# Early issue of the SSD output weights, and the FFN norm inside the merge projection, in a hybrid decoder layer

## The chip, the cores and the metric

The program runs on the 8 cores of one Trainium2 chip. Each core takes one prompt of 2048 tokens and 16 of the 128 sample tokens; no data passes between cores, and every core reads all weights for itself. The metric is the device time of the slowest core in microseconds.

## The reference

One layer: `x += W_merge(g_A*y_A + g_B*y_B + g_C*y_C)`, then `x += SwiGLU(RMSNorm(x))`, then a final RMSNorm. All three branches read the same RMSNorm(x) through one matrix `w_in`: A is a gated short convolution, B a Mamba-2 SSD (32 heads of 64, state 128, chunks of 128 tokens), C an attention into 256 memory tokens. What matters here is the end of branch B and what follows:

```python
y_b = group_rmsnorm(y_ssd, ssm_norm_w, SSM_GROUPS) @ w_ssm_out
merged = g_a * y_a + g_b * y_b + g_c * y_c          # g_* = sigmoid of columns of xn @ w_in
xp = xp + merged @ w_merge_o
xp = xp + swiglu(rmsnorm(xp, norm_ffn_w), w_gate, w_up, w_down)
```

D is 1024, the SSD's inner width 2048, the FFN's 2816. Weights are float32 in memory.

## The kernel before

A core works through four prompt tiles of 512 tokens (`tile(ti, last)`) and then the sample tokens. Within a tile: norm and transpose of x into G1, branch A, branch C, branch B, merge projection, FFN norm and transpose, FFN, final norm and store. Branch B is: the z gate (4 slabs of w_in), dt, the x/B/C blocks (24 of 128 columns, in 6 slabs), the chunked scan (4 chunks x 4 groups, software-pipelined in 14 steps), and the output stage, in which eight blocks of 128 columns are each 16 matmuls with w_ssm_out (into `ps`) and 8 matmuls with the gate columns of w_in, a sigmoid on ScalarE, a product and an addition on VectorE into `mT`. The merge projection is 64 matmuls (2 column halves x 4 row blocks x 8), the FFN 22 blocks of 8 gate and 8 up matmuls, then the down projection.

Every engine runs its own instructions in program order. A small scheduler (`Sched`) inserts a semaphore wait for each dependence: a reader waits for the last writer of each key, a writer for the last writer and all readers.

All weights pass through one ring in SBUF, `WRb`, of 16 pages; a page holds 1024 bf16 numbers in each of the 128 partitions. `wload` takes the next pages, and its DMA, which also converts float32 to bf16, is issued from the queue of POOL (GpSimd). A slab of w_ssm_out, w_merge_o or of the x/B/C columns takes four pages, a gate block or an FFN gate or up block one page, a down slab six. The slabs of the output stage are called y0 to y3 below, its gate blocks g0 to g7. The keys decide what a load waits for:

```python
for p in range(start, start + npg):
    if p in page_owner:
        prev.add(page_owner[p])
    page_owner[p] = ser
S.add("pool", ..., writes=[("wl", ser)] + [("wl", q) for q in prev], slot=("w", start))
```

A load writes its own key and the key of each slab whose pages it takes, even where it takes one page of four. The ring's places follow from the order of the loads alone. In tile 1, for example, g4 and g5 lie on pages of y0, y3 on y0 and g0, g1; in tile 0 y3 lies on g0, g1 and y1; in tile 2 y2 lies on y0, and g4 follows y2 on the same old slab. In the FFN the blocks 4 to 7 lie on the two merge slabs.

In the scan POOL also computes: for each of 16 groups of heads `S2` gives it three products (`sB` = D*x, `xddg`, the decay of `Sf`), 48 in a tile. The loads of the output stage stand in program order after the scan, so on POOL's queue after these 48. In the last tile the final state is transposed by TensorE and stored through two buffers (`ostg`) between the scan and the output stage.

`norm_transpose` takes the four row blocks in phases: four squares with their sums (ScalarE), four small operations (VectorE), four Ln and four Exp (ScalarE), then for each block the scaling (VectorE, L373), 8 transposes (TensorE, L347) and a copy into G1 (ScalarE or VectorE, in turn).

Of the kernel before, what the change touches and what calls it, by code (L numbers as in the profile page):

```python
# [7 lines left out]
BF16 = mybir.dt.bfloat16  # L8
AF = mybir.ActivationFunctionType
ALU = mybir.AluOpType  # L10
AX = mybir.AxisListType.X

D = 1024
# [5 lines left out]
EPS = 1e-6  # L19
C_SCB, C_SCC, C_SCX, C_Z, C_XBC, C_DT, C_Q, C_G = 0, 1024, 2048, 3072, 5120, 8192, 8224, 9248  # L20
# [146 lines left out]
def build(with_sample=True, dbg=None, ntiles=NT, branches='ACB', stop=0):  # L167
# [13 lines left out]
    w_in = din("w_in", [D, INC])  # L181
    w_sc_out = din("w_sc_out", [D, D])
    w_ssm_out = din("w_ssm_out", [2048, D])
# [3 lines left out]
    w_merge_o = din("w_merge_o", [D, D])  # L187
# [3 lines left out]
    nrm_bc = din("nrm_bc", [128, 4, D])  # L191
# [35 lines left out]
    X = sb("X", [128, 4, D])  # L227
    MG = sb("MG", [128, 8, T])
    G1 = sb("G1", [128, 8, T], BF16)
# [8 lines left out]
    nrm = sb("nrm", [128, D])  # L238
# [6 lines left out]
    cstb = sb("cstb", [128, 5, 128], BF16)  # L245
    abc = sb("abc", [128, 32])
    xnb = [sb("xnb0", [128, D], BF16)] * 2
    junk = sb("junk", [128, D], BF16)
    stat = sb("stat", [128, 64])
# [12 lines left out]
    ostg = [sb("ostg%d" % i, [128, D]) for i in range(2)]  # L262
# [24 lines left out]
    PS = [E(nc.psum_tensor("ps%d" % i, [128, 512], F32)) for i in range(8)]  # L287

    ident_b = cstb[:, 0, :]
# [13 lines left out]
    def nb():  # L303
        i = cnt["ps"] % 8
        cnt["ps"] += 1
        return i
# [5 lines left out]
    def ev_eng():  # L312
        cnt["rr"] += 1
        return "act" if cnt["rr"] % 2 else "dve"

    def dma_in(dst, src, wkey):
        S.add("sp", lambda g: g.dma_start(out=dst, in_=src), writes=[wkey], slot=mslot())
# [4 lines left out]
    def wload(Wap, r0, kch, c0, ncols):  # L322
        n = kch * ncols
        npg = (n + PAGE - 1) // PAGE
        start = cnt["w"]
        if start + npg > NPAGE:
            start = 0
        cnt["w"] = (start + npg) % NPAGE
        cnt["wser"] = cnt.get("wser", 0) + 1
        ser = cnt["wser"]  # L330
        prev = set()
# [4 lines that stand above are left out]
        dst = WRb[:, start * PAGE:start * PAGE + n].rearrange("p (k c) -> p k c", k=kch)  # L336
        src = Wap[r0:r0 + kch * 128, c0:c0 + ncols].rearrange("(k p) c -> p k c", p=128)
        S.add("pool", lambda g: g.dma_start(out=dst, in_=src), writes=[("wl", ser)] + [("wl", q) for q in prev], slot=("w", start))  # L338
        return dst, ("wl", ser)
# [6 lines left out]
    def tr(out, in_, idn, reads, pskey):  # L346
        S.add("pe", lambda g: g.transpose(out, in_, idn), reads=reads, writes=[pskey])  # L347

    def act(out, in_, func, reads, writes, bias=None, scale=1.0, accum=None):
        kw = {}  # L350
        if bias is not None:
            kw["bias"] = bias
        if accum is not None:
            kw["accum_out"] = accum
        S.add("act", lambda g: g.activation(out=out, in_=in_, func=func, scale=scale, **kw), reads=reads, writes=writes)  # L355
# [4 lines left out]
    def ts(eng, out, in0, s1, s2, op0, op1, reads, writes):  # L360
        if op1 is None:
            S.add(eng, lambda g: g.tensor_scalar(out=out, in0=in0, scalar1=s1, scalar2=None, op0=op0), reads=reads, writes=writes)  # L362
        else:
            S.add(eng, lambda g: g.tensor_scalar(out=out, in0=in0, scalar1=s1, scalar2=s2, op0=op0, op1=op1), reads=reads, writes=writes)  # L364

    def cp(eng, out, in_, reads, writes):
        if eng == "act":
            act(out, in_, AF.Copy, reads, writes)
        else:
            S.add(eng, lambda g: g.tensor_copy(out, in_), reads=reads, writes=writes)  # L370

    def stt(out, in0, scalar, in1, op0, op1, reads, writes):
        S.add("dve", lambda g: g.scalar_tensor_tensor(out=out, in0=in0, scalar=scalar, in1=in1, op0=op0, op1=op1), reads=reads, writes=writes)  # L373
# [31 lines left out]
    def norm_transpose(src3, P, nsub, wrow, dstT, tag, Tn):  # L405
        dma_in(nrm[:], nrm_bc[:, wrow, :], "nrm")
        xn2 = [(xnb[0], ("xnb", 0)), (ostg[1][:].bitcast(BF16)[:, 0:D], ("ostg", 1))]
        for j in range(nsub):
            act(junk[0:P, :], src3[0:P, j, :], AF.Square, [(tag, j)], ["junk", ("nst", j)], accum=stat[0:P, 48 + j:49 + j])
        for j in range(nsub):  # L410
            ts("dve", stat[0:P, 52 + j:53 + j], stat[0:P, 48 + j:49 + j], 1.0 / D, EPS, ALU.mult, ALU.add, [("nst", j)], [("nst", j)])
        for j in range(nsub):
            act(stat[0:P, 52 + j:53 + j], stat[0:P, 52 + j:53 + j], AF.Ln, [("nst", j)], [("nst", j)])
        for j in range(nsub):
            act(stat[0:P, 52 + j:53 + j], stat[0:P, 52 + j:53 + j], AF.Exp, [("nst", j)], [("nst", j)], scale=-0.5)
        for j in range(nsub):
            xn, xkey = xn2[j % 2]
            stt(xn[0:P, :], src3[0:P, j, :], stat[0:P, 52 + j:53 + j], nrm[0:P, :], ALU.mult, ALU.mult,
                [(tag, j), ("nst", j), "nrm"], [xkey])
            b = nb()  # L420
            pT = PS[b][:].bitcast(BF16)
            for k in range(8):
                tr(pT[:, k * P:(k + 1) * P] if P == 128 else pT[:, k * 128:k * 128 + P], xn[0:P, k * 128:(k + 1) * 128], ident_b[0:P, 0:P],
                   [xkey, "cstb"], ("ps", b))
            if P == 128:
                cp(ev_eng(), dstT[:, :, j * 128:(j + 1) * 128], pT[:, 0:1024].rearrange("p (k t) -> p k t", k=8),
                   [("ps", b)], [("G1", "all")])
            else:
                cp(ev_eng(), dstT[:, :, 0:P], fap(pT[:, 0:1], [[128, 8], [1, P]]), [("ps", b)], [("G1", "all")])
# [30 lines left out]
    for which, Wm, outd in (("k", w_mem_k, pmk), ("v", w_mem_v, pmv)):  # L460
        if which not in KVW:
            continue
        for cbk in range(KVN):
            if "W" in PARTS:
                slab, wk = wload(Wm, 0, 8, cbk * 512, 512)
            else:
                slab, wk = WRb[:, 0:4096].rearrange("p (k c) -> p k c", k=8), ("wl", 0)
            for mc in range(KVM):
                b = nb()
# [21 lines left out]
            if which == "k" and "K" in PARTS:  # L491
                for bb in range(4):
                    b = nb()
# [7 lines left out]
    def tile(ti, last):  # L501
        Tn = T
        P = 128
        NS = 4
# [123 lines left out]
        def branchB():  # L628
            for cbk in range(4):
                slab, wk = wload(w_in, 0, 8, C_Z + cbk * 512, 512)  # L630
                for j in range(NS):
                    b = nb()
# [4 lines left out]
            for j in range(NS):  # L637
                b = nb()
# [53 lines left out]
            pq[-2][1]()  # L692
            pq[-1][1]()
            xsk = [("xs", c) for c in range(16)]
            st4 = junk[:].bitcast(F32)
            eac4 = st4[:, 0:256].rearrange("p (j c) -> p j c", j=4)
            dsd4 = st4[:, 256:384].rearrange("p (j c) -> p j c", j=4)
# [126 lines left out]
                return (G2 if k < 8 else G3)[:, k % 8, 0:Tn]  # L824
            S.add("dve", lambda g: g.memset(stat[:, 20:21], 0.0), writes=["HBphase2", "HBphase1"] + xsk + [("zs", j, c) for j in range(4) for c in range(4)])
            for blk2 in range(4):
                slab, wk = wload(w_ssm_out, 0, 16, blk2 * 256, 256)
                for bb in range(2):
                    blk = blk2 * 2 + bb
                    b = nb()  # L830
                    for k in range(16):
                        mm(PS[b][:, 0:Tn], slab[:, k, bb * 128:(bb + 1) * 128], ynT(k), k == 0, k == 15,
                           [wk, ("G2", k % 8) if k < 8 else ("G3", k % 8)], ("ps", b))
                    slg, wkg = wload(w_in, 0, 8, C_G + 1024 + blk * 128, 128)
                    bg = nb()
                    for k in range(8):
                        mm(PS[bg][:, 0:Tn], slg[:, k, 0:128], G1[:, k, 0:Tn], k == 0, k == 7, [wkg] + xk, ("ps", bg))
                    i = blk % 2
                    act(sA[i][:, 0:Tn], PS[bg][:, 0:Tn], AF.Sigmoid, [("ps", bg)], [("sA", i)])
                    tt("dve", sB[i][:, 0:Tn], sA[i][:, 0:Tn], PS[b][:, 0:Tn], ALU.mult, [("sA", i), ("ps", b)], [("sB", i)])  # L840
                    tt("dve", mT_v[:, blk, 0:Tn], MG[:, blk, 0:Tn], sB[i][:, 0:Tn], ALU.add,
                       [("sB", i), ("MG", blk), "HBphase2"], [("mT", blk)])
# [7 lines left out]
        if branches != 'ACB':  # L850
            return
        mtk = [("mT", c) for c in range(8)]
        for cbk in range(2):
            slab, wk = wload(w_merge_o, 0, 8, cbk * 512, 512)
            for j in range(NS):
                b = nb()
                for k in range(8):
                    mm(PS[b][:, :], mT_v[:, k, j * 128:(j + 1) * 128], slab[:, k, :], k == 0, k == 7, [wk] + mtk, ("ps", b))
                tt("dve", X[:, j, cbk * 512:(cbk + 1) * 512], X[:, j, cbk * 512:(cbk + 1) * 512], PS[b][:, :], ALU.add,
                   [("X", j), ("ps", b)], [("X", j)])  # L860
        norm_transpose(X, 128, NS, 1, G1, "X", Tn)
        for fb in range(22):
            slg, wkg = wload(w_gate, 0, 8, fb * 128, 128)
            slu, wku = wload(w_up, 0, 8, fb * 128, 128)
# [431 lines left out]
```

How the kernel before makes its waits and increments, by code:

```python
        def run(e, eng):  # L120
            water = {}
            for op in self.by_eng[e]:
                need = {}
                for o in op.deps:
                    k = o.sem.num
                    if water.get(k, 0) >= o.val:
                        continue
                    if k not in need or need[k][1] < o.val:
                        need[k] = (o.sem, o.val)
                for k, (s, v) in need.items():
                    eng.wait_ge(s, v)
                    water[k] = v
                ins = op.fn(eng)
                if op.is_dma:
                    ins.then_inc(op.sem, 16)
                elif op.signal:
                    ins.then_inc(op.sem, 1)
            if e == "sp":
                for s, cnt in self.slot_count.items():
                    eng.wait_ge(ssem[s], 16 * cnt)
```

## Time and profile before

| | us |
|---|---|
| two runs | 3813.16 and 3894.2, median 3853.68 |
| the profiled execution | 3821.16 |
| its span, core 7 (the slowest; the eight lie between 3738.7 and 3819.6) | 3819.6 |
| busy in it: TensorE, VectorE, ScalarE, POOL | 2263.8, 1229.7, 959.2, 770.2 |

The rows further down come from this execution, core 7. Times are microseconds from the span's start; the scans of the four tiles begin shortly before 381, 1129, 1853 and 2580. A line number is that of the helper that records the instruction: L344 is a matmul, L338 a weight load, L355 an activation, L358 a product or sum of two tensors. The tile names (out<-in) tell the instructions apart.

### The profile page before, as it was taken

To read this page: it belongs to the slowest core of one execution; us is meant where nothing else is said; L and a number is where in the kernel's file an instruction comes from. 1 tells how busy PE (TensorE), PEld (TensorE's weight loads), DVE (VectorE), ACT (ScalarE), POOL (GpSimd) and SP (SyncE) were. 2 spreads that over 40 slices of the span, in tenths; PEclk is the share of its full clock that TensorE was granted. 3 is DMA by queue.
4 is the path that set the end of the run, shared out by engine and by line. 5 is a ranking of instruction groups with operands and counts; after the bars stand their busy time and mean duration, and the time that the engine had idled before them with its cause. 6 is when DMAs were issued, how large, how long until landed. Compare 5 with 4: busy or idle time off the path is not lost.

```text
span 3819.6 us, 39632 instructions; the slowest of 8 cores (3738.7 to 3819.6 us)
## 1 busy us (share of the span) xinstructions
PE 2263.8 (59%) x11878; PEld 1046.0 (27%) x11878; DVE 1229.7 (32%) x2656; ACT 959.2 (25%) x2088; POOL 770.2 (20%) x759
## 2 busy tenths in 40 slices
PE   5778457757784678679547858784477312232112
PEld 2333223323332233234223323332233210120011
DVE  2124542122245321323552122245321114346610
ACT  2134431022344210234441111344311103310000
POOL 1211221312113222211231312112213010013310
PEclk8889668979886789789768879896688655555555
DMA  8973037979620489987008999640389596665498
GB/s 148 111 91 59 1 44 89 113 121 132 85 36 1 50 96 137 129 96 111 1 10 94 106 147 103 89 67 1 49 97 118 107 167 203 159 132 154 137 155 132
DMA packets 615311, 370.48 MB, mean 97 GB/s; under 512 B 394768, under 2 KB 586768, under 8 KB 615088
## 3 DMA queue, kind: packets, MB, share of 16 engines
q0 software_dynamic: 584752, 286.10, 61.2%
q1 hardware_dynamic: 30352, 81.85, 6.6%
q8 instruction: 101, 1.65, 0.2%
q14 instruction: 106, 0.87, 0.1%
HBM read 608.44 MB, written 29.14 MB: 167 GB/s over the span
## 4 chain that ended last, share of the span: by engine, by line
DMA 34%; PE 31%; DVE 13%; issue 11%; ACT 7%; POOL 3%; DVEq 1%; SPq 0%; ACTq 0%; POOLq 0%
PE ps L344 30%; DMA WRb<-w_in 13%; DMA WRb<-w_ffn_gate 6%; DMA WRb<-w_ffn_down 5%; DMA WRb<-w_ffn_up 4%; DVE MG L358 3%; DVE sA L358 2%; POOL HB L358 2%; PE ps L347 2%; DMA WRb<-w_ssm_out 1%; POOL WRb L338 1%; ACT sB L355 1%; DVE acs L1080 1%; DMA ostg<-st_sconv 1%; ACT Sf L355 1%
## 5 line engine op out<-in xcount | busy, mean ns | idle before, releaser
L344 PE MATMUL ps<-G,WRb 128*128 128x512 bf16 (+2 forms) x6432 | 1245.9, 349 | 388.0 <-DMA WRb<-w_in 163.8
L344 PEld LDWEIGHTS ps<-G,WRb 128*128 128x128 bf16 x6432 | 541.7, 102 | 1048.4 <-issue 552.5
L338 POOL DMA_DIRECT2D WRb<-w_in x269 | 235.8, 885 | 1461.1 <-PE ps L344 833.7
L355 ACT ACTIVATE sA<-ps 128x512 f32<-128x512 f32 (+1 forms) x294 | 142.7, 486 | 889.5 <-PE ps L344 850.2
L344 PE MATMUL ps<-WRb,HB 128*128 128x512 bf16 x960 | 228.6, 403 | 50.2 <-DMA WRb<-w_ffn_down 36.5
L355 ACT ACT_TABLE_LOAD x56 | 71.8, 1283 | 409.6 <-DVE eac L364 228.9
L358 DVE TENSOR_TENSOR HB<-sA,ps 128x512 bf16<-128x512 f32 x88 | 60.5, 688 | 350.3 <-PE ps L344 339.2
L358 POOL TENSOR_TENSOR sB<-HB,hp 128x512 f32<-128x512 bf16 x64 | 66.6, 1041 | 519.1 <-ACT sB L355 410.9
L347 PE MATMUL ps<-cstb,ynb 128*128 128x128 bf16 x256 | 35.1, 286 | 215.4 <-ACT ynb L355 158.9
L355 ACT ACTIVATE junk<-X 128x1024 bf16<-128x1024 f32 (+1 forms) x53 | 56.0, 1056 | 371.7 <-DVE X L358 294.2
L344 PEld LDWEIGHTS ps<-WRb,HB 128*128 128x128 bf16 x960 | 97.7, 103 | 181.1 <-issue 82.3
L358 DVE TENSOR_TENSOR sB<-sA,ps 128x512 f32<-128x512 f32 (+1 forms) x80 | 46.7, 584 | 306.8 <-ACT sA L355 279.1
L347 PE MATMUL ps<-cstb,xnb 128*128 128x128 bf16 (+1 forms) x152 | 17.9, 292 | 208.8 <-DVE xnb L373 208.8
L344 PE MATMUL ps<-WRb,G 128*128 128x512 bf16 (+3 forms) x728 | 136.6, 348 | 7.0 <-DMA WRb<-w_merge_o 5.9
L358 DVE TENSOR_TENSOR X<-X,ps 128x512 f32<-128x512 f32 (+1 forms) x68 | 46.7, 687 | 276.0 <-PE ps L344 276.0
L358 DVE TENSOR_TENSOR MG<-HB,ps 128x1024 f32<-128x1024 f32 (+1 forms) x48 | 75.7, 1577 | 168.7 <-POOL HB L358 78.4
L338 POOL DMA_DIRECT2D WRb<-w_ffn_up x94 | 85.6, 911 | 207.4 <-DMA WRb<-w_ffn_gate 194.2
L344 PE MATMUL ps<-X,cstf 16*128 16x512 f32 x64 | 62.3, 1103 | 106.8 <-DVE MG L358 106.8
L344 PE MATMUL ps<-xb,dg 128*128 128x512 bf16 x384 | 102.2, 389 | 26.3 <-DVE xb L370 18.6
L338 POOL DMA_DIRECT2D WRb<-w_ffn_gate x94 | 85.5, 909 | 135.3 <-PE ps L344 79.3
L362 DVE TENSOR_SCALAR dg<-cstb,cw 128x128 bf16<-128x128 bf16 x384 | 100.1, 261 | 32.4 <-DVE dg L362 2.0
L358 POOL TENSOR_TENSOR HB<-HB,MG 128x2048 f32<-128x2048 f32 x16 | 71.7, 4484 | 170.4 <-DVE MG L358 170.4
(183 smaller groups left out, 2982.6 us busy)
## 6 DMA issues: line engine op xcount, KB each, us to landing
WRb<-w_in POOLq DMA_DIRECT2D x72, 1024.0 KB, 13.0
WRb<-w_in POOLq DMA_DIRECT2D x192, 256.0 KB, 9.5
WRb<-w_ffn_down POOLq DMA_DIRECT2D x20, 1408.0 KB, 12.6
WRb<-w_ffn_gate POOLq DMA_DIRECT2D x88, 256.0 KB, 15.6
WRb<-w_ffn_up POOLq DMA_DIRECT2D x88, 256.0 KB, 16.2
WRb<-w_ssm_out POOLq DMA_DIRECT2D x20, 1024.0 KB, 11.2
HB<-cache_k SPq DMA_DIRECT2D x16, 1024.0 KB, 6.5
HB<-cache_v SPq DMA_DIRECT2D x16, 1024.0 KB, 8.8
```

Of the source, the lines that this page charges most:

```text
L338: S.add("pool", lambda g: g.dma_start(out=dst, in_=src), writes=[("wl", ser)] + [("wl", q) for q in prev], slot=("w", start))
L344: S.add("pe", lambda g: g.matmul(out, lhsT, rhs, start=start, stop=stop), reads=reads, writes=[pskey])
L347: S.add("pe", lambda g: g.transpose(out, in_, idn), reads=reads, writes=[pskey])
L355: S.add("act", lambda g: g.activation(out=out, in_=in_, func=func, scale=scale, **kw), reads=reads, writes=writes)
L358: S.add(eng, lambda g: g.tensor_tensor(out=out, in0=in0, in1=in1, op=op), reads=reads, writes=writes)
L362: S.add(eng, lambda g: g.tensor_scalar(out=out, in0=in0, scalar1=s1, scalar2=None, op0=op0), reads=reads, writes=writes)
L1080: S.add("dve", lambda g: g.tensor_reduce(out=ssc, in_=prod.rearrange("p (a d) -> p a d", d=256), op=ALU.add, axis=AX), reads=["prod"], wri ...
```

## The change

Two edits, both in `tile`. First, six loads of the output stage (y0, g0, g1, y1, g2, g3) are issued before the scan instead of after it; the output stage takes them from `ypre`. Their order among the loads is the same, and so is every place in the ring. Second, the merge projection loads both slabs at once and goes by row block (both column halves of one block, then the next); the norm of a row block follows directly behind its two additions, and its transposes and copy stand in program order behind the next block's matmuls. The DMA of the norm weights moves ahead of the merge. The call of `norm_transpose` there is gone.

```diff
             xsk = [("xs", c) for c in range(16)]
+            ypre = {}
+            for blk2 in range(2):
+                ypre[("y", blk2)] = wload(w_ssm_out, 0, 16, blk2 * 256, 256)
+                for bb in range(2):
+                    ypre[("g", blk2 * 2 + bb)] = wload(w_in, 0, 8, C_G + 1024 + (blk2 * 2 + bb) * 128, 128)
...
             for blk2 in range(4):
-                slab, wk = wload(w_ssm_out, 0, 16, blk2 * 256, 256)
+                slab, wk = ypre.pop(("y", blk2)) if ("y", blk2) in ypre else wload(w_ssm_out, 0, 16, blk2 * 256, 256)
...
-                    slg, wkg = wload(w_in, 0, 8, C_G + 1024 + blk * 128, 128)
+                    slg, wkg = ypre.pop(("g", blk)) if ("g", blk) in ypre else wload(w_in, 0, 8, C_G + 1024 + blk * 128, 128)
...
-        for cbk in range(2):
-            slab, wk = wload(w_merge_o, 0, 8, cbk * 512, 512)
-            for j in range(NS):
+        dma_in(nrm[:], nrm_bc[:, 1, :], "nrm")
+        mslabs = [wload(w_merge_o, 0, 8, cbk * 512, 512) for cbk in range(2)]
+        xn2 = [(xnb[0], ("xnb", 0)), (ostg[1][:].bitcast(BF16)[:, 0:D], ("ostg", 1))]
+        pendn = [None]
+        for j in range(NS):
+            for cbk in range(2):
+                slab, wk = mslabs[cbk]
                 b = nb()
                 for k in range(8):
                     mm(PS[b][:, :], mT_v[:, k, j * 128:(j + 1) * 128], slab[:, k, :], k == 0, k == 7, [wk] + mtk, ("ps", b))
                 tt("dve", X[:, j, cbk * 512:(cbk + 1) * 512], X[:, j, cbk * 512:(cbk + 1) * 512], PS[b][:, :], ALU.add,
                    [("X", j), ("ps", b)], [("X", j)])
-        norm_transpose(X, 128, NS, 1, G1, "X", Tn)
+            act(junk[:, :], X[:, j, :], AF.Square, [("X", j)], ["junk", ("nst", j)], accum=stat[:, 48 + j:49 + j])
+            ts("dve", stat[:, 52 + j:53 + j], stat[:, 48 + j:49 + j], 1.0 / D, EPS, ALU.mult, ALU.add, [("nst", j)], [("nst", j)])
+            act(stat[:, 52 + j:53 + j], stat[:, 52 + j:53 + j], AF.Ln, [("nst", j)], [("nst", j)])
+            act(stat[:, 52 + j:53 + j], stat[:, 52 + j:53 + j], AF.Exp, [("nst", j)], [("nst", j)], scale=-0.5)
+            xn, xkey = xn2[j % 2]
+            stt(xn[:, :], X[:, j, :], stat[:, 52 + j:53 + j], nrm[:, :], ALU.mult, ALU.mult, [("X", j), ("nst", j), "nrm"], [xkey])
+
+            def trp(j=j, xn=xn, xkey=xkey):
+                b = nb()
+                pT = PS[b][:].bitcast(BF16)
+                for k in range(8):
+                    tr(pT[:, k * 128:(k + 1) * 128], xn[:, k * 128:(k + 1) * 128], ident_b, [xkey, "cstb"], ("ps", b))
+                cp(ev_eng(), G1[:, :, j * 128:(j + 1) * 128], pT[:, 0:1024].rearrange("p (k t) -> p k t", k=8), [("ps", b)], [("G1", "all")])
+            if pendn[0]:
+                pendn[0]()
+            pendn[0] = trp
+        pendn[0]()
```

## Rows read from the trace of the kernel before

**Rows 1.** The page's chain that ended last, by line (share of the span).

```profile
PE ps L344 30%; DMA WRb<-w_in 13%; DMA WRb<-w_ffn_gate 6%; DMA WRb<-w_ffn_down 5%; DMA WRb<-w_ffn_up 4%; DVE MG L358 3%; DVE sA L358 2%; POOL HB L358 2%; PE ps L347 2%; DMA WRb<-w_ssm_out 1%; POOL WRb L338 1%; ACT sB L355 1%; DVE acs L1080 1%; DMA ostg<-st_sconv 1%; ACT Sf L355 1%
```

**Rows 2.** Windows, tiles 1, 0: length; busy PE, PEld, DVE, ACT, POOL; clock; DMA share; GB/s.

```profile
1129.00:1274.00 145.00, 68.28 (x453) 37.63 (x454) 74.90 (x147) 60.79 (x147) 44.95 (x42) 0.69 0.00 1
...
1288.40:1360.80 72.40, 52.16 (x194) 20.84 (x193) 11.61 (x19) 6.79 (x11) 13.88 (x15) 0.82 0.76 87
...
1376.50:1389.70 13.20, 4.07 (x33) 3.15 (x34) 7.28 (x11) 5.67 (x15) 4.37 (x5) 0.59 0.95 90
...
1389.70:1540.00 150.30, 126.01 (x528) 52.67 (x528) 20.71 (x32) 15.86 (x26) 40.10 (x45) 0.91 1.08 115
...
543.60:605.80 62.20, 49.55 (x192) 20.05 (x192) 11.04 (x16) 6.06 (x9) 9.55 (x10) 0.86 0.80 95
```

**Rows 3.** Timeline of POOL, tile 1: start, us, instruction, idle before and releaser.

```profile
1274.37 1.20 POOL L338 DMA_DIRECT2D WRb<-w_ssm_out  x1
...
1288.35 0.88 POOL L338 DMA_DIRECT2D WRb<-w_in  x1 [11.90 <-DMA WRb<-w_in]
...
1333.63 1.14 POOL L338 DMA_DIRECT2D WRb<-w_ssm_out  x1 [4.62 <-PE ps L344]
...
1352.11 1.75 POOL L338 DMA_DIRECT2D WRb<-w_merge_o  x2 [4.04 <-PE ps L344]
...
1371.55 0.87 POOL L338 DMA_DIRECT2D WRb<-w_ffn_up  x1 [14.69 <-DMA WRb<-w_ffn_gate]
1376.57 0.87 POOL L338 DMA_DIRECT2D WRb<-w_ffn_gate  x1 [4.15 <-DMA WRb<-w_ffn_up]
...
1384.48 0.90 POOL L338 DMA_DIRECT2D WRb<-w_ffn_gate  x1
```

**Rows 4.** Timeline of TensorE, tile 1, output stage to FFN.

```profile
1288.38 13.09 PE L344 MATMUL ps<-G,WRb 128*128 128x512 bf16 x48
...
1345.15 12.00 PE L344 MATMUL ps<-G,WRb 128*128 128x512 bf16 x48 [6.55 <-DMA WRb<-w_ssm_out]
...
1389.68 24.01 PE L344 MATMUL ps<-G,WRb 128*128 128x512 bf16 x104 [1.01 <-DVE G L370]
```

**Rows 5.** Timeline of TensorE and POOL, output stage of tiles 0, 2 and 3.

```profile
543.60 16.85 PE L344 MATMUL ps<-G,WRb 128*128 128x512 bf16 x64 [2.20 <-ACT G L355]
...
577.19 1.16 POOL L338 DMA_DIRECT2D WRb<-w_ssm_out  x1
...
2014.71 23.78 PE L344 MATMUL ps<-G,WRb 128*128 128x512 bf16 x96 [1.85 <-ACT G L355]
...
2042.49 0.87 POOL L338 DMA_DIRECT2D WRb<-w_in  x1 [8.72 <-DMA WRb<-w_ssm_out]
...
2765.54 0.87 POOL L338 DMA_DIRECT2D WRb<-w_in  x1 [2.39 <-PE ps L344]
...
2782.54 1.14 POOL L338 DMA_DIRECT2D WRb<-w_ssm_out  x1 [5.91 <-PE ps L344]
```

**Rows 6.** Timeline of ScalarE, tile 3, copies of the final state before its stores.

```profile
2742.92 0.28 ACT L355 ACTIVATE ostg<-ps 128x128 f32<-128x128 f32 x1 [1.79 <-DMA pssm<-ostg]
...
2751.84 0.28 ACT L355 ACTIVATE ostg<-ps 128x128 f32<-128x128 f32 x1 [6.60 <-DMA pssm<-ostg]
```

**Rows 7.** Timeline of POOL, TensorE and VectorE, tile 0, x/B/C blocks and scan.

```profile
333.87 0.87 POOL L338 DMA_DIRECT2D WRb<-w_in  x1 [10.67 <-PE ps L344]
...
342.79 1.89 PE L344 MATMUL ps<-G,WRb 128*128 128x512 bf16 x8
...
391.24 0.69 DVE L358 TENSOR_TENSOR sA<-sA,sB 128x512 f32<-128x512 f32 x1 [0.17 <-DVE sA L358]
```

**Rows 8.** Timeline of VectorE and ScalarE, tile 1, merge and FFN norm.

```profile
1366.22 0.69 DVE L358 TENSOR_TENSOR X<-X,ps 128x512 f32<-128x512 f32 x1 [2.01 <-PE ps L344]
...
1372.18 1.06 ACT L355 ACTIVATE junk<-X 128x1024 bf16<-128x1024 f32 x1 [14.23 <-DVE X L358]
...
1380.62 1.28 DVE L373 SCALAR_TENSOR_TENSOR xnb<-X,stat,nrm 128x1024 bf16<-128x1024 f32 x1 [1.80 <-ACT stat L355]
```

## The prediction, before the changed kernel ran

> **What bounds the kernel now.** All eight cores do the same work; core 7 is the slowest, and its trace is read here. First the chain that ended last [rows 1]: TensorE matmuls of L344 hold 30% of it, and the weight loads into the ring WRb nearly as much (w_in 13%, the three FFN matrices 15%, w_ssm_out 1%). So neither engine time nor bytes alone set the end; what counts is when a load may be issued. The change touches three stretches of each of the four prompt tiles, so I read those, in tile 1, by windows [rows 2]. In the chunked scan (from 1129) the DMA engines are idle (share 0.00, 1 GB/s). The SSD output stage behind it (from 1288) lasts 72.40 us, of which TensorE works 52.16. The stretch of the FFN norm (from 1376) lasts 13.20 us with 4.07 of TensorE. The FFN then runs with the DMA engines full (1.08).
>
> Next the timeline of the queue that issues the loads, POOL's [rows 3]. The reader should see that a load takes under 1.2 us to issue and that POOL then sits until an earlier load has *landed*. The reason is in wload: whoever overwrites one page of a four-page slab becomes the last writer of that whole slab's key, so the next load into its other pages waits for that newcomer's landing, although the page has long been free. A gate block after a slab waited 11.90 us (1288.35), and a single 256 KB load alone still costs a step of 5.0 us (1371.55 to 1376.57). This chain begins when POOL leaves the scan (1274.37), passes y3 (the last w_ssm_out slab, 1333.63) and the merge slabs (1352.11), and goes on one landing after another through the first eight FFN blocks. TensorE waits for it: 6.55 us for y3 [rows 4], and later in the FFN again. So **the end of a tile is set by the time at which this chain of loads arrives at the FFN**; the norm gap lies beside it.
>
> **The prefetch.** Order and ring places of all loads stay as they are; six (y0, g0, g1, y1, g2, g3; twelve pages of sixteen) are only issued ahead of the scan's 48 POOL operations. At the scan's end they are resident, and the chain starts at the seventh load. What then holds it back is TensorE's release of the pages, worked out tile by tile.
>
> Tile 1: y2 is issued at 1274.4, at once. g4 overwrites y0, which is free after 40 matmuls of the stage. 48 took 13.09 us from 1288.38 [rows 4]; at 0.231 us each later (24.01 / 104) 40 take 11.2. So g4 goes at 1299.6, g5 one step of 5.0 later, and y3, which waits for g5, at 1309.6 instead of 1333.63: **24.0 us earlier**. TensorE reaches y3's first block at 144 matmuls, 1288.38 + 13.09 + 96 x 0.231 = 1323.6; y3 needs 11.5 us (1333.63 to 1345.15), lands at 1321, and is in time. From y3 to the merge slabs nothing changes (18.5 us): they go at 1328 instead of 1352.11.
>
> Tile 0: here y3 also overwrites y1, which needs 88 matmuls: 16.85 us for 64 [rows 5] and 24 x 0.231 = 5.5, so 566.0 instead of 577.19: **11.2 us**. Tile 2: y2 overwrites y0, so it waits for 40 matmuls (23.78 / 96 x 40 = 9.9) and g4 for y2's landing (8.72 + 1.14 of issue): 2034.5 instead of 2042.49: **8.0 us**. Tile 3: g4 was already released by TensorE (2765.54); two steps of 5.0 put y3 at 2775.5 instead of 2782.54: **7.0 us**. Tile 3 also stores the final state through two staging buffers before its output stage. Stores beside quiet DMA engines held a buffer for 1.79 us, one beside the weight loads for 6.60 [rows 6]. With the loads gone from there TensorE can start some **5 us** earlier (bounds 0 and 8).
>
> Sum: 24.0 + 11.2 + 8.0 + 7.0 + 5 = **55 us**.
>
> **What the prefetch costs in front of the scan.** POOL is in order, so the scan's first products (sB, xdd, the decay of Sf) are now queued behind the six issues and their waits, and VectorE waits for sB. In tile 0, the tightest, g0 waits for x/B/C block 15, which ends at 342.79 + 1.89 = 344.7 [rows 7]. Four landings follow: g0's behind y0 (12.8, the wait and issue at 1288.35), g1's (5.0), y1's (11, as y3's) and g2's (5.0), together 34, so POOL is free at about 380. VectorE adds sB at 391.24. The cover is some 10 us; I take nothing. If the cover were gone every us would go into the scan's start; if POOL's products no longer share time with VectorE's small operations there could be a gain of a few us. Bounds: -3 and +18 us a tile (the rival below).
>
> Here a rule of the Trainium skill speaks against the change. Rows first: the slab issue in the x/B/C stage, between VectorE's bf16 operations, took 0.87 us [rows 7], the single FFN load 0.87 [rows 3]. The page "SBUF — State Buffer", section "SBUF: two separate sides", says that GpSimd and VectorE share one pair of ports as an exclusive lock, so that GpSimd can't write a load's descriptors while a VectorE operation holds it. By it the six loads would be held up and POOL freed later. The equal durations don't show that.
>
> **The merge with the norm inside.** Same matmuls, in row-block order: the second 8 need the second merge slab, so TensorE waits early for it instead of working through 32 on the first. In exchange three of the four row blocks are normed under the merge. But VectorE is in order: two adds (0.69 each), the wait for ScalarE's square (1.06), the small statistics, then the scaling (1.28) [rows 8]. That is 3.7 us and, by the gaps between these rows, an estimated 5.3 for a block, against 3.7 for TensorE's 16 matmuls (16 x 0.231). So VectorE sets the pace: 4 x 5.3 and some 4 us at both ends, 25 us from the second slab's landing to the FFN's first matmul. In tile 1, with both slabs asked for at 1328 and the second estimated to land 15 us later (as the fifth load of that burst landed 19 us after 1352.11, by 1371.55), this is 1368 instead of 1389.68 [rows 4], 22 us earlier, nearly the shift of the loads. The fused norm by itself is therefore worth about **nothing**: the FFN's loads, not its first matmul, are what is late next. Its bounds are a gain of the gap's 13.20 - 4.07 = 9 us a tile [rows 2] and a loss of 5 (FFN blocks 4 to 7 overwrite the merge slabs, which are now both released at the merge's end). The norm weights' DMA on SP only moves in the program; it was free to go long before.
>
> **How it adds up.** The profiled execution took 3821.2 us (span 3819.6), 0.8% below the median of the two runs shown, 3853.7. 3821 - 55 = **3766 us**.
>
> **Rivals.**
> *The idle time comes off in full.* If the stage's idle time (72.40 - 52.16 = 20 us in tile 1, 62.20 - 49.55 = 12.7 in tile 0 [rows 2], taken for the others too) and the 7 us by which the norm gap can shrink both vanish, that is about 20 + 3 x 12.7 + 4 x 7 + 5 = 91 us: 3730. For it: the DMA engines are idle during the scan. Against it: the FFN's loads are still chained, and full engines (1.08) can't give back what the norm saves.
> *The merge order gives part back.* FFN block 4 follows its predecessors at about the time when the merge now ends (tile 1: 1328 + 15 + 16 = 1359 against 1384.48 - 24 = 1360 [rows 3]). If VectorE takes 7 us a block, the chain slips 5 to 7 us a tile: 55 - 24 = 31, so 3790.
> *Slower: POOL late into the scan.* If each of the four landings takes the longest wait seen here (14.69 + 0.87 [rows 3]), POOL is free at 408 and sB ready at 409, 18 us late a tile, 71 in all: 3837. It decides from 10 us of delay a tile on, and turns the sign at 24. For it: all eight cores now load there at the same time as the x/B/C weights. Against: that stage's loads wait for TensorE, not for bytes (10.67 us for PE [rows 7]). The port rule above would act this way.
> *It doesn't do what it says.* The six loads are early but y3 isn't, since its predecessors are slow for another reason: 3815.
>
> **How the numbers follow.** Forecast 0.58 (3742 to 3788), idle time in full 0.16, merge order 0.16, late POOL 0.06, no effect 0.04. The range goes from 3715 (the full case and some more) to 3837. Two per cent, 76 us, is about what a measurement of this kernel can tell. Against the profiled execution the forecast is 1.4% less, against the median of the runs 2.3%; so *faster by over 2%* holds the full case, the lower end of the forecast and a part for the reference, 0.38; *within* 0.58; *slower* 0.04.
>
> **What would show it.** Right: w_ssm_out issues before the scan; POOL free before VectorE wants sB; in tile 1 no wait between the scan and the fifth block, y3 about 21 us behind the stage's first matmul; the merge about 24 us long with VectorE as its releaser; the FFN's chained steps unchanged. Wrong: the scan starts later; the merge slabs don't move up; or the FFN's first loads are released by the merge's matmuls. The forecast fails most easily at the step "y3 waits for g5": if single loads land faster beside idle DMA engines, or slower beside eight cores, every tile moves by twice that.

## The result, and the profile after

The changed kernel took 3799.07 us (median of 32 runs), the kernel before 3828.26 (31 runs beside them). The ratio is 0.9926, interval [0.9906, 0.9945]: 0.74% less, about 28 us where 55 were forecast. The profiled execution took 3801.06 us, span 3799.5, again on core 7. Ratios leave out executions in which half of the chip ran at a lower granted clock, while medians hold them all, so the quotient of two medians can differ from the ratio.

First the page's chain that ended last, by engine, before:

```profile
DMA 34%; PE 31%; DVE 13%; issue 11%; ACT 7%; POOL 3%; DVEq 1%; SPq 0%; ACTq 0%; POOLq 0%
```

and after, by engine and by line [rows 1]:

```profile
DMA 34%; PE 30%; DVE 13%; issue 11%; ACT 7%; POOL 3%; DVEq 1%; ACTq 0%; SPq 0%; POOLq 0%
PE ps L344 28%; DMA WRb<-w_in 15%; DMA WRb<-w_ffn_gate 5%; DMA WRb<-w_ffn_down 5%; DMA WRb<-w_ffn_up 5%; DVE MG L358 3%; DVE sA L358 3%; POOL HB L358 2%; PE ps L347 2%; POOL WRb L338 1%; DMA WRb<-w_sc_out 1%; ACT sB L355 1%; DMA WRb<-w_merge_o 1%; DVE acs L1105 1%; DVE Sf L358 1%
```

w_ssm_out has left the chain, the other loads have not: it is as much a chain of loads as before. The windows of tile 1 (output stage, merge with its norm, FFN; columns as in [rows 2]):

```profile
1281.50:1332.00 50.50, 43.06 (x195) 19.08 (x193) 11.62 (x19) 6.79 (x11) 9.02 (x10) 0.94 0.59 66
1332.00:1365.40 33.40, 20.35 (x97) 8.88 (x98) 12.28 (x18) 9.33 (x19) 5.72 (x7) 0.81 0.97 105
1365.40:1515.60 150.20, 125.50 (x528) 52.05 (x528) 19.94 (x29) 15.57 (x25) 39.62 (x45) 0.92 1.03 111
```

The output stage fell from 72.40 us to 50.50; the FFN took 150.30 and takes 150.20. POOL's timeline of tile 1 [rows 3]:

```profile
1267.52 1.20 POOL L338 DMA_DIRECT2D WRb<-w_ssm_out  x1
1292.31 0.87 POOL L338 DMA_DIRECT2D WRb<-w_in  x1 [23.58 <-PE ps L344]
1297.24 0.87 POOL L338 DMA_DIRECT2D WRb<-w_in  x1 [4.06 <-DMA WRb<-w_in]
1302.27 1.14 POOL L338 DMA_DIRECT2D WRb<-w_ssm_out  x1 [4.16 <-PE ps L344]
...
1320.76 1.75 POOL L338 DMA_DIRECT2D WRb<-w_merge_o  x2 [4.28 <-DMA WRb<-w_in]
...
1343.37 0.88 POOL L338 DMA_DIRECT2D WRb<-w_ffn_up  x1 [18.23 <-DMA WRb<-w_ffn_gate]
1348.49 0.87 POOL L338 DMA_DIRECT2D WRb<-w_ffn_gate  x1 [4.25 <-DMA WRb<-w_ffn_up]
```

Only y2 is left behind the scan (1267.52). g4 waits for TensorE, g5 and y3 follow in steps of 5.0. The row puts y3's wait down to TensorE, but g5 had landed 0.59 us before y3 was issued, on this core and on the seven others, so it is g5's landing that y3 waited for. From y3 to the merge slabs it takes 18.49 us, as before, and several of the FFN's first loads still wait for a landing (18.23, 4.25). TensorE beside it [rows 4]:

```profile
1281.54 43.03 PE L344 MATMUL ps<-G,WRb 128*128 128x512 bf16 x192
1332.01 3.57 PE L344 MATMUL ps<-WRb,HB 128*128 128x512 bf16 x8 [7.45 <-DMA WRb<-w_merge_o]
1338.74 7.03 PE L344 MATMUL ps<-WRb,HB 128*128 128x512 bf16 x24 [3.16 <-DMA WRb<-w_merge_o]
...
1365.39 28.19 PE L344 MATMUL ps<-G,WRb 128*128 128x512 bf16 x120 [1.12 <-DVE G L370]
```

The 192 matmuls of the output stage run as one group; the 6.55 us for y3 are gone. In their place TensorE waits 7.45 and 3.16 us for the merge slabs, which are no earlier against y3 than before.

POOL in the other tiles, y3 in tile 0, then y2, g4 and y3 in tile 2, and g4, g5 and y3 in tile 3 [rows 5]:

```profile
570.90 1.14 POOL L338 DMA_DIRECT2D WRb<-w_ssm_out  x1 [4.58 <-PE ps L344]
...
2011.70 1.20 POOL L338 DMA_DIRECT2D WRb<-w_ssm_out  x1 [27.53 <-PE ps L344]
2021.55 0.87 POOL L338 DMA_DIRECT2D WRb<-w_in  x1 [8.64 <-DMA WRb<-w_ssm_out]
...
2028.77 1.15 POOL L338 DMA_DIRECT2D WRb<-w_ssm_out  x1
...
2745.58 0.87 POOL L338 DMA_DIRECT2D WRb<-w_in  x1 [35.36 <-PE ps L344]
2750.55 0.87 POOL L338 DMA_DIRECT2D WRb<-w_in  x1 [4.10 <-DMA WRb<-w_in]
2757.65 1.14 POOL L338 DMA_DIRECT2D WRb<-w_ssm_out  x1 [6.22 <-PE ps L344]
```

ScalarE's copies of the final state in tile 3 [rows 6], the second and the last:

```profile
2726.97 0.28 ACT L355 ACTIVATE ostg<-ps 128x128 f32<-128x128 f32 x1 [1.79 <-DMA pssm<-ostg]
...
2739.96 0.28 ACT L355 ACTIVATE ostg<-ps 128x128 f32<-128x128 f32 x1 [1.77 <-DMA pssm<-ostg]
```

No copy waits 6.60 us for a store any more; on ScalarE the longest such wait is 2.08. Now the start of the scan in tile 0 [rows 7], POOL's timeline: first and last of the six loads, first and last of the six products behind them.

```profile
344.54 1.14 POOL L338 DMA_DIRECT2D WRb<-w_ssm_out  x1 [8.56 <-DMA WRb<-w_in]
...
378.93 0.87 POOL L338 DMA_DIRECT2D WRb<-w_in  x1 [4.62 <-ACT dsd L355]
379.82 1.05 POOL L358 TENSOR_TENSOR sB<-HB,hp 128x512 f32<-128x512 bf16 x1
...
384.82 1.03 POOL L358 TENSOR_TENSOR Sf<-Sf,junk 128x512 f32<-128x512 f32 x1
```

VectorE at the same time:

```profile
379.23 6.67 DVE L370 CAST nbh<-junk 128x32 bf16<-128x32 f32 x1
386.00 0.19 DVE L358 TENSOR_TENSOR nbl<-junk,nbh 128x32 bf16<-128x32 f32 x1
...
396.21 0.69 DVE L358 TENSOR_TENSOR sA<-sA,sB 128x512 f32<-128x512 f32 x1 [0.17 <-DVE sA L358]
```

POOL is free of the loads at 379.80, where 380 was forecast, and sB is there 15 us before VectorE adds it (396.21). But a cast that takes 0.18 us elsewhere lasts 6.67, until POOL's products end. Last, VectorE's four scalings in the merge of tile 1 [rows 8]:

```profile
1346.42 1.28 DVE L373 SCALAR_TENSOR_TENSOR xnb<-X,stat,nrm 128x1024 bf16<-128x1024 f32 x1 [2.04 <-ACT stat L355]
...
1351.36 1.28 DVE L373 SCALAR_TENSOR_TENSOR ostg<-X,stat,nrm 128x1024 bf16<-128x1024 f32 x1 [0.69 <-ACT stat L355]
...
1356.30 1.28 DVE L373 SCALAR_TENSOR_TENSOR xnb<-X,stat,nrm 128x1024 bf16<-128x1024 f32 x1 [0.69 <-ACT stat L355]
...
1361.83 1.29 DVE L373 SCALAR_TENSOR_TENSOR ostg<-X,stat,nrm 128x1024 bf16<-128x1024 f32 x1 [0.69 <-ACT stat L355]
```

4.9 to 5.5 us from one to the next, against 5.3 forecast.

### The profile page after: what moved, and what is told of

Read it like the earlier page. It is cut to its first block, busy times and chain, and to the rows that moved or that the text cites. A ratio compares the mean times of both kernels' runs of the same rounds, so it can differ in the third digit from the quotient of the medians.

```text
span 3799.5 us, 39636 instructions; the slowest of 8 cores (3720.1 to 3799.5 us)
## 1 busy us (share of the span) xinstructions
PE 2240.8 (59%) x11878; PEld 1035.2 (27%) x11878; DVE 1244.3 (33%) x2656; ACT 961.7 (25%) x2088; POOL 770.1 (20%) x759
## 4 chain that ended last, share of the span: by engine, by line
DMA 34%; PE 30%; DVE 13%; issue 11%; ACT 7%; POOL 3%; DVEq 1%; ACTq 0%; SPq 0%; POOLq 0%
PE ps L344 28%; DMA WRb<-w_in 15%; DMA WRb<-w_ffn_gate 5%; DMA WRb<-w_ffn_down 5%; DMA WRb<-w_ffn_up 5%; DVE MG L358 3%; DVE sA L358 3%; POOL HB L358 2%; PE ps L347 2%; POOL WRb L338 1%; DMA WRb<-w_sc_out 1%; ACT sB L355 1%; DMA WRb<-w_merge_o 1%; DVE acs L1105 1%; DVE Sf L358 1%
## 5 line engine op out<-in xcount | busy, mean ns | idle before, releaser
L344 PE MATMUL ps<-G,WRb 128*128 128x512 bf16 (+2 forms) x6432 | 1220.5, 344 | 356.2 <-DMA WRb<-w_in 162.8
L344 PE MATMUL ps<-WRb,HB 128*128 128x512 bf16 x960 | 241.3, 416 | 79.5 <-DMA WRb<-w_merge_o 40.6
```

What stands on the lines that cost most here:

```text
L344: S.add("pe", lambda g: g.matmul(out, lhsT, rhs, start=start, stop=stop), reads=reads, writes=[pskey])
```

## The experiments

The theory: the chain of landings sets a tile's end, since a load that takes one page of a slab becomes the last writer of the whole slab; the early loads only move the chain's start. The rivals: the fused merge is what gives time back, or POOL's late products are.

The table holds stretches read from the traces: for each core and tile the distance between two instructions, the median of the eight cores, and the sum over the four tiles. They are from the end of the x/B/C blocks (the last conv matmul before the scan) to the first matmul of the output stage; from there to the issue of y3; from there again to the first matmul of the merge; from the merge's to the FFN's first matmul; from that to the last down matmul; and the whole.

| kernel (trace) | x/B/C to output | output to y3 | output to merge | merge to FFN | FFN | whole |
|---|---|---|---|---|---|---|
| before | 701.3 | 132.6 | 245.5 | 116.9 | 597.6 | 1665.0 |
| before, second trace | 701.3 | 132.0 | 243.5 | 116.3 | 601.9 | 1664.0 |
| changed | 702.2 | 94.0 | 205.0 | 133.6 | 588.4 | 1630.8 |
| prefetch alone | 702.8 | 94.1 | 204.5 | 116.8 | 599.2 | 1624.7 |
| fused merge alone | 701.1 | 131.7 | 245.2 | 133.0 | 584.5 | 1667.3 |
| changed, cast on ScalarE | 706.0 | 93.9 | 201.9 | 133.4 | 578.9 | 1618.9 |
| prefetch alone, loads spread | 697.0 | 97.1 | 205.5 | 116.9 | 610.9 | 1632.3 |
| changed, norm a block later | 702.1 | 94.9 | 205.5 | 109.5 | 623.0 | 1641.7 |
| changed, page-exact waits | 697.5 | 63.9 | 188.3 | 114.6 | 501.3 | 1502.1 |
| before, page-exact waits | 705.6 | 65.2 | 197.8 | 113.5 | 507.1 | 1529.5 |
| page-exact, prefetch alone | 699.1 | 65.5 | 192.7 | 113.8 | 508.2 | 1514.3 |
| page-exact, spread, norm later | 696.7 | 63.4 | 187.6 | 90.9 | 514.3 | 1490.4 |
| page-exact, prefetch, norm later | 697.5 | 63.4 | 189.1 | 94.9 | 517.4 | 1503.9 |

The two executions of the kernel before differ by up to some 4 us in a column. The experiments' traces and times were taken in three groups, each on another chip and with its own runs of the kernel before: its median was 3823.45 us for the prefetch alone, the fused merge alone, the cast and the changed kernel with page-exact waits; 3871.97 for the prefetch with loads spread, the norm a block later, and page-exact waits on the kernel before and with the prefetch alone; 3822.49 for the last two of the table and the second trace. So a stretch of the second group may be longer for its chip: with the same FFN, the prefetch with loads spread takes 610.9 us there, the prefetch alone 599.2 in the first group.

**The prefetch alone.** The change's first half on the old merge and norm; the fused part is left as in the kernel before.

> The six loads ahead of the scan alone; merge and norm as before. Theory: the prefetch moved the chain of loads up by some 37 us over the four tiles, and the fused merge, whose first FFN matmul moved up by only 20, gave 8 to 15 of it back. Then this kernel is faster than the full change, 35 to 45 us below before, and the time from the first merge matmul to the first FFN matmul is 29 us a tile again instead of 32 to 37. Rival: the second half of the FFN is bound by the bytes of its loads, so what is gained before it is given back there whatever the merge does; then this kernel is within 5 us of the full change, 24 to 32 us below before.

3782.49 us, ratio 0.9909 [0.9874, 0.9945]. That is some 35 us below before (21 to 48 by the interval), and the interval overlaps that of the change, so the time doesn't tell the two expectations apart. Merge to FFN is back at 116.8, and the FFN takes as long as before. The whole gain of the change is the prefetch's.

**The fused merge alone.** The change's second half on the old loads.

> The merge by row block with the norm inside, no prefetch. Theory: VectorE's order makes the stretch from merge to FFN 3 to 7 us longer in each tile, part of it hidden behind the chained loads: 0 to 15 us above before. Rival: the fused norm closes the gap in TensorE and is worth something by itself: 10 to 20 us below before.

3825.54 us, ratio 1.002 [0.9995, 1.0046]: no gain, as the theory had it, and the rival's 10 to 20 us lie outside the interval. Merge to FFN is 16 us longer than before in four tiles, the FFN 13 to 17 shorter. Its matmuls start later while its loads are as they were, so most of the delay is hidden again.

**The cast on ScalarE.** The row of 6.67 us suggested that this one cast suffers beside POOL.

```diff
-                cp("dve", nbh4[:, j, :], nbias4[:, j, :], [("nbias4", j)], [("nbh", j)])
+                cp("act", nbh4[:, j, :], nbias4[:, j, :], [("nbias4", j)], [("nbh", j)])
```

> The full change, with the bf16 copy of nbias moved from VectorE to ScalarE; everything else as in the full change. Theory: the copy on VectorE was held for 6.67 us while POOL worked off its queued products, by the port the two share; ScalarE has no such copy to wait with, so in tile 0 the scan starts 5 us sooner and the total falls by 3 to 8 us. Rival: POOL's lateness itself delays the scan (its first product is needed); then the scan starts no sooner, and the total is within 3 us of the full change.

3779.03 us, ratio 0.9917 [0.9885, 0.9949], not to be told from the change. The cast is no longer held, and the next VectorE operation is. Core 6, VectorE:

```profile
378.00 6.33 DVE L358 TENSOR_TENSOR nbl<-junk,nbh 128x32 bf16<-128x32 f32 x1 [0.42 <-ACT nbh L355]
384.25 0.21 DVE L370 COPY acs<-ps 128x64 f32<-128x64 f32 x1
```

and POOL there, the last load and the last product:

```profile
377.34 0.88 POOL L338 DMA_DIRECT2D WRb<-w_in  x1 [4.35 <-ACT dsd L355]
...
383.24 1.03 POOL L358 TENSOR_TENSOR Sf<-Sf,junk 128x512 f32<-128x512 f32 x1
```

The theory of the cast falls. In tile 0 the scan's first matmul does move up (7.4 us behind the x/B/C blocks as the median of the cores, 13.6 in the change), since on more cores the held operation now stands behind it; but the output stage starts no sooner (177.1 us behind those blocks, 175.9 in the change). What repeats is the place: in the traces of the changed kernel, of the prefetch alone and of this one, 38 VectorE operations of this kind (small ones of the scan's start, a few of its first products) last 4.9 to 6.8 us; 35 of them begin while POOL issues the last load ahead of its products, the other three under its second product, and all end within 0.3 us of the last product. In tile 0 of the changed kernel each of the eight cores has one, in the other tiles three cores in all. The two traces of the kernel before have none, nor have those with spread loads or page-exact waits.

**The loads spread.** The prefetch alone, with one of the six loads issued after each of the six first `S2` from the scan's second chunk on, instead of all six ahead of the scan.

```diff
+            def load_one():
+                if ahead:
+                    n, i = key = ahead.pop(0)
+                    ypre[key] = ...
...
+                    if j >= 1:
+                        load_one()
```

> The six loads alone (merge and norm as before), but each issued behind the POOL products of one group of the scan's second and third chunks, so that POOL never waits for a landing with products behind it. Theory: the loads ahead of the scan make POOL late, its six queued products then run in one burst, and VectorE's small operations stand still behind them; spread out, the scan starts and ends where it did before (3 us sooner in tile 0, about 1 in the others than with the loads ahead of it), and the output stage keeps its gain: 38 to 46 us below before. Rival: the scan's delay has another cause, or the loads now disturb the scan's middle: 25 to 36 us below before.

3849.36 us, ratio 0.9866 [0.9798, 0.9934]. The scan starts 10.6 us behind the x/B/C blocks in all tiles, as before, where the prefetch ahead of it gave 13.5, 11.3, 11.5 and 10.7; no VectorE operation is held, and the gain at y3 stays (97.1). So the late scan comes from the loads' place ahead of it, and costs about 6 us (702.8 against 697.0). On core 7 of the changed kernel the rows of tile 0 account for it. In the kernel before five small operations of 0.18 or 0.19 us lose 3.4 us in all beside POOL's products; behind the loads these five lose nothing, but one operation loses 6.5. That is 3.1 us more, and the scan starts 3.2 later (13.8 against 10.6). In tile 2 seven of its eight cores have one more slow operation there, of 1.0 to 1.6 us, and start 0.8 to 1.4 later. What the 6 us are worth in time is within the interval and isn't shown.

**Page-exact waits.** The changed kernel, in which a load still waits for the writer and the readers of each slab that it overwrites, but no longer becomes that slab's last writer. Nothing else differs.

```diff
-    def add(self, eng, fn, reads=(), writes=(), slot=None):
+    def add(self, eng, fn, reads=(), writes=(), slot=None, over=()):
...
-        for k in writes:
+        for k in list(writes) + list(over):
             dep(self.lastw.get(k))
...
-        S.add("pool", ..., writes=[("wl", ser)] + [("wl", q) for q in prev], slot=("w", start))
+        S.add("pool", ..., writes=[("wl", ser)], over=[("wl", q) for q in prev], slot=("w", start))
```

> The full change, and a load that takes a page of an old slab waits for that slab's load and its readers, but no longer becomes the slab's last writer; so two loads into pages of one slab no longer wait for each other's landing. Theory: the chain of landings sets the end of every tile, so with the chain gone the output stage, the merge and the FFN's first eight blocks move together: 60 to 120 us below the full change. Rival: the DMA engines are full from the merge on (share about 1), so the loads only wait in their queue instead of on POOL: 0 to 20 us below the full change.

3628.75 us in the profiled execution (median of all 3762.8), ratio 0.9526 [0.9492, 0.956]: some 150 us below the change's 0.9926. POOL's timeline in tile 1, core 1 (the slowest here):

```profile
1228.01 1.75 POOL L338 DMA_DIRECT2D WRb<-w_in  x2 [24.86 <-PE ps L344]
1229.86 1.14 POOL L338 DMA_DIRECT2D WRb<-w_ssm_out  x1
...
1259.10 0.87 POOL L338 DMA_DIRECT2D WRb<-w_ffn_gate  x1 [7.62 <-PE ps L344]
...
1281.61 0.88 POOL L338 DMA_DIRECT2D WRb<-w_ffn_gate  x1 [17.26 <-PE ps L344]
```

g4 and g5 go together and y3 right behind; the FFN's loads go in groups of two, six and eight and then one by one, each as TensorE frees its page; every wait is for TensorE, none for a landing. The windows of the output stage, the merge and the FFN:

```profile
1216.00:1262.90 46.90, 44.30 (x195) 19.35 (x194) 11.62 (x19) 6.80 (x11) 11.95 (x14) 0.94 0.84 95
1262.90:1291.40 28.50, 18.22 (x97) 8.48 (x98) 12.27 (x18) 9.34 (x19) 8.44 (x10) 0.86 1.12 111
1291.40:1415.70 124.30, 118.62 (x528) 52.41 (x528) 19.95 (x29) 15.58 (x25) 37.48 (x42) 0.97 1.23 130
```

The FFN is 26 us shorter than in the change, with TensorE busy in 118.62 of 124.30 us; its bytes move at 130 GB/s instead of 111, and the DMA engines' share rises from 1.03 to 1.23, so a share of about 1 was no limit and the rival falls. The theory predicted too little, in its own direction: most of the gain is in the FFN, with 44 one-page loads a tile (87 of the 129 us in the four tiles).

**Page-exact waits on the kernel before.** The same edit without the change.

> The kernel before with the page-exact waits alone, neither prefetch nor fused merge. Theory: what the prefetch bought was a shorter chain of landings, so without the chain most of its worth is gone: this kernel alone is 120 to 170 us below before. Rival: prefetch and page-exact waits cure different things and add up, so this one is about the page-exact full change less 28 to 35: 145 to 155 us below before with the output stage no shorter than 58 us a tile.

3683.27 us, ratio 0.9498 [0.9441, 0.9555]: some 194 us below before, more than the theory or the rival had. The output stage lasts 49 us a tile (197.8 in four), where the rival needed 58. The page's chain, which DMA led by 34% to 31% in the kernel before, has turned over:

```profile
PE 45%; DMA 20%; DVE 14%; issue 10%; ACT 8%; POOL 2%; DVEq 1%; SPq 1%; ACTq 0%; POOLq 0%
```

**Page-exact waits with the prefetch alone.**

> Page-exact waits and the prefetch, merge and norm as before. Theory: with the loads no longer last, the time of the FFN's first matmul counts in full; the fused merge took about as long from its first matmul to the FFN (27 to 29 us) as the old order, so this kernel is within 10 us of the page-exact full change. Rival: with the loads out of the way the fused norm shows its worth, and this one is 15 to 30 us slower than the page-exact full change.

3705.88 us, ratio 0.9471 [0.9413, 0.9529]. Beside the 0.9498 this is a gain of 0.3% with intervals that overlap: once the chain is gone, nothing can be told of the prefetch. Beside the page-exact full change (0.9526, on another chip) it is some 20 us lower, again with overlapping intervals: outside the theory's 10 us, and on the other side from the rival, so the fused merge shows no worth here either. The scan starts on time (10.6 us in all tiles) with the six loads ahead of it, because they no longer wait for one another: on core 7 the last of them is issued 13 us before the x/B/C blocks of tile 0 end, in the change 6 us after.

**The norm one block later.** The changed kernel with each block's statistics, scaling and transposes moved one block further back, so that VectorE never waits for ScalarE's square.

```diff
+            if j >= 1:
+                scaled(j - 1)
+            if j >= 2:
+                trp(j - 2)
```

> The full change, with the norm of a row block taken apart: its small statistics stand behind the next block's first addition, its scaling behind the next block's second, its transposes one block later still, so that VectorE never waits for ScalarE. Theory: VectorE's order makes the stretch from the first merge matmul to the FFN's first 32 to 37 us; taken apart it is 5 to 8 us a tile shorter, 24 to 29, and the total falls by 5 to 15 us. Rival: the second merge slab's landing sets that stretch, and it stays at 31 or more.

Merge to FFN falls from 133.6 to 109.5 (31.0, 26.6, 26.3, 25.5 by tile): VectorE's order was what made the fused stretch long. In time no gain is shown: 3826.66 us, ratio 0.9898 [0.9856, 0.994], beside 0.9926 for the change with an interval that overlaps. The FFN takes 623.0 instead of 588.4, of which some 12 may belong to the chip; that its first matmul comes earlier and then waits for the same loads fits this, but wasn't tested apart.

**The parts together.** Page-exact waits, spread loads, and the norm one block later.

> Page-exact waits, the six loads spread over the scan's later chunks, and the fused norm delayed by one row block: the parts that each helped, together. The chain theory says that with page-exact waits TensorE's own work and the FFN's loads set the end, so early loads and the norm's order bring little more: a time between 0.935 and 0.950 of the kernel before, at most 20 us below page-exact waits with the prefetch alone (0.947). The merge stretch should be 25 to 31 us a tile as before with the pipelined norm, and the scan should start as early as without the prefetch. The rival (VectorE's waits and the late scan start were always on the path, only covered by the chain) says that both parts now count in full, 20 us for the norm and 15 for the scan: 0.93 to 0.937.

3606.63 us, ratio 0.9459 [0.943, 0.9488], the lowest ratio here. It lies where the chain theory put it, and above the rival's range. Two details were missed: the merge stretch is 20.8 to 24.8 us a tile, shorter than expected, as both slabs now land before TensorE is there; and of the 24 us that the norm's order gains there, 13 are lost again in the FFN (514.3 against 501.3). Against page-exact waits with the prefetch alone (0.9471) it is no clear gain.

**The same with the six loads ahead of the scan.**

> The same with the six loads ahead of the scan, as in the change. If the burst of late products on GpSimd behind the loads delays the scan, this is 5 to 15 us slower than the spread loads; if page-exact waits already let GpSimd into the scan in time, the two are equal within 5 us.

3633.4 us, ratio 0.9507 [0.9473, 0.9541]. The scan starts on time in both (10.6), so by that account they should be equal; yet by the ratios this is 18 us slower, with intervals that overlap only a little. The traces put 14 us in the tiles and the rest outside them, and no row tells why. Whether there is a difference, and from what, stays open.

**The kernel before, traced again.**

> The kernel before, unchanged, for a second trace. If core 7 of the first trace was not typical, the distance from the output stage's first matmul to the issue of y3 in tile 1 is now 40 us or less on core 7 (45.2 in the first trace, median of its eight cores 40.2); if the longer distance belongs to that core, it is again 44 to 46 us.

3820.1 us. From the output stage's first matmul to y3 in tile 1 it is 38.9 us on core 7 (45.2 in the first trace), 38.2 to 46.5 over the eight cores (37.2 to 45.2), medians 39.9 and 40.2. The long distance belonged to that core in that execution, not to the kernel.

## Why the prediction was off

The mechanism was right, down to the places: the chain's start moved, y3 came 20.7 us behind the stage's first matmul in tile 1 (21.2 forecast), the merge slabs followed y3 by 18.49 (18.5), POOL left the loads at 379.8 (380), the FFN's step was 5.1 (5.0). The sign and the range hold. The size was twice what was measured, 55 us against 28. By terms (medians of eight cores; for before the mean of its two traces; us gained):

| term | forecast | measured |
|---|---|---|
| y3 in tile 1 | 24.0 | 19.3 |
| y3 in tile 0 | 11.2 | 10.8 |
| y3 in tile 2 | 8.0 | 4.7 |
| y3 in tile 3 | 7.0 | 3.8 |
| stores of the final state | 5 | 4.8 |
| the scan's start and length | 0 | -6.0 |
| fused merge, in merge and FFN | 0 | about -1 to -6 |
| the rest of the span | 0 | about -5 |

*The step "y3 at 1309.6 instead of 1333.63: 24.0 us earlier" is mis-sized on its near side.* What comes after TensorE's start was worked out from durations and held within 1 us in tiles 0 and 1. What was before was one core in one execution: 45.2 us to y3 in tile 1, 5 above the median of the cores, and 1.3 and 1.2 above it in tiles 2 and 3. There the far side was 2.0 us short as well. In tile 2 (core 7), y2 went 11.5 us after TensorE's start instead of 9.9. In tile 3 the "two steps of 5.0" took 11.6 us (median): on core 7 the second was 7.10, because g5 took 6.50 to land. A step of one load was 4.8 to 7.7 us on the cores in tiles 1 and 3, so 5.0 is near its low end. These four terms miss 11.6 us, some 8 before and 4 behind.

*The step "The cover is some 10 us; I take nothing" failed*, though POOL was free when forecast and sB was never late. The cover reckoned with dependences alone. The loads put POOL's first products directly behind a load, and a VectorE operation with no dependence on them stood still until the sixth had ended. The scan started later, which the prediction had named as a sign of being wrong. In the kernel before, five such products ran just as close upon each other, with no load ahead of them, beside the same small operations, and the same cast lasted 1.02 us:

```profile
373.50 1.04 POOL L358 TENSOR_TENSOR xdd<-HB,junk 128x512 bf16<-128x512 bf16 x1 [19.28 <-DVE junk L358]
374.50 1.04 POOL L358 TENSOR_TENSOR Sf<-Sf,junk 128x512 f32<-128x512 f32 x1
...
373.56 1.02 DVE L370 CAST nbh<-junk 128x32 bf16<-128x32 f32 x1
374.69 0.90 DVE L358 TENSOR_TENSOR nbl<-junk,nbh 128x32 bf16<-128x32 f32 x1
```

That bears on the rule which the prediction set aside. The page "SBUF — State Buffer" of the Trainium skill, section "SBUF: two separate sides", says that whichever of the two engines starts first holds the shared port pair for its whole instruction and the other fully blocks. The 6.67 us agree with a block; that it falls on VectorE was not weighed, since only the loads' issues were looked at. By the rule one instruction is waited for (1.04 us here); the rows show six, so the measurement goes further than the page.

*"The fused norm by itself is worth about nothing" held, with a small loss.* Its pace was forecast at 5.3 us a block and is 4.9 to 5.5; 25 us from the second slab's landing to the FFN's first matmul, and 26.7 were measured (1338.74 to 1365.39). What the merge stretch loses (16 to 17 us in four tiles) the FFN returns by 11 to 15. Alone the edit gives 1.002, between 2 us gained and 18 lost by its interval; the prefetch without it gives 0.9909 beside 0.9926, with intervals that overlap. So a cost is likely and not proved. The rival of the merge order named a size (3790) near the result, but its condition, 7 us a block, wasn't met, and the FFN's fourth block wasn't released by the merge.

*The rest of the span*, outside the stretches, grew by about 5 us (median of the cores 2130.6, in the two traces of before 2127.4 and 2123.3). The prefetch alone has 2121.7 there, the fused merge alone 2127.3; no cause was shown.

*"The FFN then runs with the DMA engines full (1.08)"* took a busy share for a limit. With page-exact waits the share in the FFN is 1.23 and the FFN 26 us shorter in tile 1, so its loads were held by waits and not by bytes.

What the prediction saw and didn't follow up: "although the page has long been free". The sentence names a wait without a reason, and the working then took it as given. Removing it is worth 5.0% on the kernel before, seven times the change.

## What to carry over

When a chain of waits sets the end, ask of each wait in it what it protects, before moving where the chain begins: the early loads gained 0.9%, taking out a wait that protected nothing gained 5.0%, and after that the early loads gained nothing that could be told. Take the near side of a difference from several cores or executions, as carefully as the far side is worked out. Work queued behind early issues on an in-order engine starts directly behind them; look for what else it holds up, and not only for who waits for its results.

## What the runs showed of the hardware

A VectorE operation that began while GpSimd issued a load directly ahead of six products of 1.04 us was held until the sixth had ended: 6.2 to 6.8 us for operations of 0.18, whichever operation it was (a cast, an operation on two tensors), 35 times in three traces. Three more, of 128x512 elements, began under the second product and were held for the rest, 5.0 to 5.2 us. In tile 0 of the changed kernel each of the eight cores has one of either kind. Where the products began without a load ahead of them, in the kernel before, VectorE got in between them: five such operations took 0.57 to 1.08 us each. That the load is what makes the difference was not tested apart from the time at which the products start. And cores that run the same program on the same weights differ by 8 us in one stretch of 40 (37.2 to 45.2 in one trace, 38.2 to 46.5 in the other), with other cores long each time.
